# Eight page slots in place of four, more page tiles in the first softmax, and the cache rolls and a bias tile moved

### Which function is being tuned?

```python
z = x @ w_in + b_in                                  # queries, keys, values, gates; 28 blocks of 128 columns and merge gates
# NSA mixer, 8 query heads, 2 kv heads of 64
chunks = kv[:, :, :2]                                # k_cmp, v_cmp of the paged cache, 16 rows to a chunk
hid = gelu(chunks[:-1] @ w1[first half] + chunks[1:] @ w1[second half] + pe_term)
k_cmp, v_cmp = hid @ w2                              # 63 compressed keys of a sample, 15 of the prompt
p_c = masked_softmax(q @ k_cmp + bias)               # over compressed keys
score = p_c summed over heads @ overlap + forced     # which 16 blocks of 64 keys are read
p_s = masked_softmax(q @ k_sel[top blocks] + bias)   # over selected keys
p_w = masked_softmax(q @ k_win + bias)               # over a window of 512
y_nsa = g0 * p_c @ v_cmp + g1 * p_s @ v_sel + g2 * p_w @ v_win
# dilated mixer, 3 groups (window 128, 512, 2048; dilation 1, 4, 16) of 4 heads
y_dil = softmax over groups of the log sums, times each group's attention
x = layer_norm(alpha * x + (gate * (y_nsa @ w_br_nsa) + gate * (y_dil @ w_br_dil)) @ w_o)
x = layer_norm(alpha * x + square(relu(x @ w_ff1)) @ w_ff2)
# outputs: x, the new key and value rows, and each window cache rolled by the 4 new rows
```

### What was edited?

Eight page slots take the place of four. Slots 4 and 5 lie in `qd`, 6 and 7 in `yT`, which are both filled later in the layer. So the load of tile t waits for tile t - 8's transposes (count t - 7), SP loads both halves of the even tiles, POOL those of the odd ones, and eight tiles are asked for at a layer's start. The clearing of `qd` and the eight copies into it move from setup and from z to DVE in group 1, and the output of group 0 is kept in `y_first` (one copy) until group 1, when ACT makes the four copies into `yT` (`keep_y`).

```diff
-PG_SLOTS = 4
+PG_SLOTS = 8
-        pages = sb("pages", [128, PG_SLOTS, 2, 384])
+        pages = sb("pages", [128, 4, 2, 384])
+        qd_flat, y_flat = qd[:, :, :, :, :, :].rearrange("p a b c d e -> p (a b c d e)"), yT[:, :, :].rearrange("p a b -> p (a b)")
+        pg_slot = [pages[:, s] for s in range(4)] + [v[:, 768 * i:768 * i + 768].rearrange("p (s f) -> p s f", s=2) for v in (qd_flat, y_flat) for i in range(2)]
+        y_first = pt[:, 14, :]
...
+                    if t % 2 != 0:
+                        return
-                    if t == 0:
+                    if t < 2:
-                    sp.wait_ge(kst.sem, kst.after(l, t - 3))
+                    if t in (4, 5):
+                        sp.wait_ge(mg_mm.sem, mg_mm.after(l, 0))
+                        sp.sem_inc(sp_steps, 1)
+                    sp.wait_ge(kst.sem, kst.after(l, t - 7))
                     sp.sem_inc(sp_steps, 1)
-                    sp.wait_ge(rg.sem, rg.after(l, max(t - 3, 0)))
+                    sp.wait_ge(rg.sem, rg.after(l, max(t - 7, 0)))
-                    sp.dma_start(pages[0:64, s], page(b, 2 * m)[:, :, 0:3].rearrange(
-                        "o (q s) c h d -> (o q) s (c h d)", s=2)).then_inc(pg_rdy[s].sem, 16)
+                    for h in range(2):
+                        sp.dma_start(pg_slot[s][64 * h:64 * h + 64], page(b, 2 * m + h)[:, :, 0:3].rearrange(
+                            "o (q s) c h d -> (o q) s (c h d)", s=2)).then_inc(pg_rdy[s].sem, 16)
...
-                for t in range(4):
+                for t in range(8):
-                todo += [(Z_TILE + t - 4, load_tile, t) for t in range(4, 20)]
+                todo += [(Z_TILE + t - 8, load_tile, t) for t in range(8, 24)]
...
-                for t in range(20, 25):
+                for t in range(24, 29):
                     load_tile(t)
                 load_kv(3)
-                for t in range(25, 32):
+                for t in range(29, 32):
-                sp.wait_ge(kst.sem, kst.after(l, 29))
+                sp.wait_ge(kst.sem, kst.after(l, 25))
```

```diff
+                def act_keep_cmp(t, b):
+
+                    act.wait_ge(cmpt.sem, cmpt.after(l, t + 1))
+                    A.copy(cmp_cols(t), bank(b).rearrange("p (f n j) -> p f j n", f=4, n=16)).then_inc(t_ev.sem, 1)
+                def keep_y(g, src):
+
+                    o_v = src.rearrange("p (b h q r t) -> p h r q b t", b=4, h=2, q=2, r=2)
+                    for h in range(2):
+                        for r in range(2):
+                            last = A.copy(yT[64 * r:64 * r + 64, 2 * h:2 * h + 2, SEQ + 16 * g:SEQ + 16 * g + 16].rearrange("p q (b t) -> p q b t", b=4),
+                                          o_v[64 * h:64 * h + 64, h, r])
+                    return last
...
+                    if g == 0:
+                        act_keep_cmp(16, 0)
...
+                        act_keep_cmp(17, 1)
+                        act_keep_cmp(18, 0)
+                        regroup(20)
+                        act_keep_cmp(19, 1)
+                        regroup(21)
...
```

```diff
+                    elif k == 6:
+                        sp.wait_ge(hid_mm.sem, hid_mm.after(l, 8))
-                        kv_dma(k, buf[:, 0:1024].rearrange("p (h n) -> p h n", h=4),
+                        kv_dma(k, toep_nsa[k - 6].rearrange("p (h n) -> p h n", h=4),
-                    if b in (0, 2):
+                    if b == 0:
                         sp.wait_ge(hid_mm.sem, hid_mm.after(l, 8))
+                    elif b == 2:
+                        sp.wait_ge(biased.sem, biased.after(l, 4))
+                load_kv(6)
                 load_k(0)
-                load_k(2)
                 gate_unit(3)
-                load_kv(6)
...
+                load_k(2)
```

```diff
-                with act.Fori(0, 4) as j:
-                    act.wait_ge(ff2_mm.sem, ff2_mm.after(l, 4 * j + 1))
-                    act.sem_inc(act_steps, 1)
-                    roll(cache_dil_w2048, d2048_sample, bass.ds(j + 4, 1))
-                roll(cache_dil_w128, d128_sample, slice(0, DB))
+                for j, n in enumerate((1, 4, 8, 11)):
+                    act.wait_ge(ff2_mm.sem, ff2_mm.after(l, n))
+                    roll(cache_dil_w2048, d2048_sample, slice(j + 4, j + 5))
```

More of the change, by code:

```diff
@@ L845, in _ @@
                 load_kv(2)
-                for t in range(20, 32):
+                for t in range(24, 32):
                     load_tile(t)
@@ L1398, in _ @@
                     if g == 0:
-                        for t in range(19, K1_AHEAD):
+                        dve.wait_ge(t_ev.sem, t_ev.after(l, 20))
+                        for t in range(20, K1_AHEAD):
                             keep_cmp(t, t % 2)
@@ L1904, in _ @@
                         page_scores(1, 0)
+                    else:
+                        pe.wait_ge(kp_ev.sem, kp_ev.after(l, 1))
+                        pe.wait_ge(swap.sem, swap.after(l, 1))
+                        for qt in range(2):
+                            for ch in range(4):
+                                for r in range(2):
+                                    rows = slice(64 * r, 64 * r + 64)
+                                    last = mm(bank(2 * r, 16 * (4 * qt + ch), 15), zf[rows, QN + ch, 128 * qt:128 * qt + 128],
+                                              kpT[rows, 0 if ch // 2 == r else 1, 0:15])
+                        last.then_inc(pc_mm.sem, 1)
                     for x in range(2):
@@ L2028, in _ @@
                 last.then_inc(pc_t.sem, 1)
+                fill(4)
                 p_scores(1)
```

188 lines of the change are left out of this document (90 added, 98 removed).

### What does the profiler show before the change?

The page is one execution under the profiler, slowest core; times in us unless marked ns, Lnnn a source line. Parts: engine busy times, 40 slices in busy tenths (PEclk is TensorE's granted clock), DMA queues, the critical chain, the costliest instruction groups (busy, mean ns, idle before and its releaser), DMA issues.

```text
span 1518.6 us, 23928 instructions
## 1 busy us (share of the span) xinstructions
PE 1417.3 (93%) x9098; PEld 1144.1 (75%) x9098; DVE 344.9 (23%) x894; ACT 304.7 (20%) x801; POOL 158.9 (10%) x268
## 2 busy tenths in 40 slices
PE   7999959989989999999999997698999999999996
PEld 4777746767769987777977776576776799777786
DVE  1222041244412211000112222313443222110002
ACT  1112132234310211000121222413432112110003
POOL 2111414100000000000201123340000010000000
PEclk9999989999999999999999999899999999999998
DMA  9896445675663666555845653666756637555544
GB/s 292 239 238 164 131 98 148 206 254 198 207 203 138 206 214 242 188 200 195 253 147 175 179 156 93 145 184 228 239 182 198 244 112 249 193 193 178 186 162 141
DMA packets 212772, 288.39 MB, mean 190 GB/s; under 512 B 14186, under 2 KB 201788, under 8 KB 211388
## 3 DMA queue, kind: packets, MB, share of 16 engines
q1 hardware_dynamic: 193573, 190.25, 41.6%
q10 hardware_dynamic: 9047, 71.53, 12.5%
q0 software_dynamic: 10048, 25.19, 6.2%
HBM read 277.03 MB, written 72.49 MB: 230 GB/s over the span
## 4 chain that ended last, share of the span: by engine, by line
PE 88%; DVE 4%; DMA 4%; ACT 2%; issue 2%; SPq 1%; ACTq 0%; DVEq 0%
PE psum L1595 80%; PE psum L1599 8%; DMA w_ring<-in_w_in 1%; DMA pages<-in_cache_nsa_kv 1%; DMA w<-in_cmp_w 1%; DVE pt L1464 0%; DVE logit L1352 0%; DMA pages<-out 0%; SPq L563 0%; ACT xT L1164 0%; ACT logit L1068 0%; DVE logit L1522 0%; DVE logit L1331 0%; DVE arena L1545 0%; DVE regrouped L1311 0%
## 5 line engine op out<-in xcount | busy, mean ns | idle before, releaser
L1595 PE MATMUL psum<-arena,w_ring 128*128 128x144 f32 (+3 forms) x3584 | 679.5, 352 | 4.0 <-DVE arena L1573 2.3
L1595 PEld LDWEIGHTS psum<-arena,w_ring 128*128 128x128 f32 x3584 | 577.5, 190 | 106.7 <-issue 6.5
L1595 PE MATMUL psum<-xT,w_ring 128*128 128x288 f32 (+1 forms) x1472 | 365.2, 402 | 5.2 <-DMA w_ring<-in_w_in 5.2
L1595 PEld LDWEIGHTS psum<-xT,w_ring 128*128 128x128 f32 x1472 | 267.2, 192 | 79.9 <-issue 12.2
L1573 DVE TENSOR_TENSOR arena<-arena 128x288 f32 x64 | 29.3, 458 | 195.9 <-ACT arena L1176 195.9
L798 POOL DMA_DIRECT2D pages<-in_cache_nsa_kv x64 | 38.3, 598 | 264.0 <-ACT regrouped L917 132.1
L1176 ACT ACTIVATE arena<-psum 128x288 f32<-128x288 f32 x64 | 26.3, 411 | 193.3 <-PE psum L1595 193.3
L1599 PE MATMUL psum<-ident,regrouped 128*128 128x128 f32 x364 | 57.6, 289 | 4.0 <-ACT regrouped L917 2.4
L862 POOL TENSOR_TENSOR arena<-arena 128x144 f32<-128x144 f32 x24 | 11.7, 489 | 444.6 <-DVE arena L1568 443.3
L1261 DVE COPY arena<-psum 128x512 f32<-128x512 f32 x66 | 45.5, 690 | 49.5 <-PE psum L1599 48.2
L1599 PEld LDWEIGHTS psum<-ident,regrouped 128*128 128x128 f32 x364 | 45.4, 150 | 10.1 <-issue 4.2
(11 more groups left out here) (235 smaller groups left out, 1111.9 us busy)
## 6 DMA issues: line engine op xcount, KB each, us to landing
w_ring<-in_w_ff SPq DMA_DIRECT2D x64, 1024.0 KB, 5.4
w_ring<-in_w_in SPq DMA_DIRECT2D x44, 1024.0 KB, 7.0
out<-in_cache_dil_w ACTq DMA_DIRECT2D x8, 1984.0 KB
pages<-in_cache_nsa_kv POOLq DMA_DIRECT2D x64, 192.0 KB, 4.2
pages<-in_cache_nsa_kv SPq DMA_DIRECT2D x64, 192.0 KB, 4.6
w_ring<-in_w_o SPq DMA_DIRECT2D x8, 1024.0 KB, 7.2
out<-in_cache_nsa_win ACTq DMA_DIRECT2D x8, 992.0 KB
arena<-in_cache_dil_w SPq DMA_DIRECT2D x46, 128.0 KB, 4.6
```

Of the source, the lines that this page charges most:

```text
L1595: return T.matmul(out, w, x, start=start, stop=stop, **kw)
```

### What were the times without the change?

| | |
|---|---|
| median of 3 runs | 1523.63 us (1523.35 to 1528.11) |
| profiled execution | 1520.23 us, span 1518.6 us |
| busy | PE 1417.3 us (93%), DVE 344.9 (23%), ACT 304.7 (20%), POOL 158.9 (10%) |
| DMA | 288.39 MB, mean 190 GB/s |
| chain that ended last | PE 88%, DVE 4%, DMA 4%, ACT 2%, issue 2%, SP's queue 1% |
| mean granted clock of PE | 0.979 of full |

### What happened to the run time?

The edit saved 2.6% of the run time.

The changed kernel takes 1485.88 us (median of 4, 1481.74 to 1487.74) beside 1524.54 for the kernel before, a ratio of 0.9742 [0.9721, 0.9764]: 38.7 us faster, where 1486 had been predicted. Its profiled execution, 1487.74 us, is the slowest of those four; that of the kernel before, 1520.23 us, is faster than all four of the runs beside it.

What follows compares the result with a forecast made beforehand. PE is busy 93% of the time, so only its holes count: 20.4 + 12.0 + 7.0 - 2.0 = 37.4 us off the profiled 1520.23 gives 1482.8, plus 3.4 for the median: 1486. Range for 8 in 10: 1474 to 1502.

Steps and rivals of the forecast that it cites:

- A, pages and the first softmax: PE's waits for page loads and first softmax on DVE: gain 10.2 us a layer, 20.4 in all.
- Two tiles bring tile 24 to 217.5: Layer 0: after the value products, tiles 20 and 21 at about 0.9 us each; tile 24 started at 221.98 before.
- B, the small softmax: Prompt's softmax over compressed keys: its 16 products move ahead of the values; gain 6.0 us a layer, 12.0 in all.
- C, the start of layer 1: First w_in block no longer behind rolled copies, lands about 755, layer norm sets the pace: gain 7 us, bounds 0 and 8.
- D, the start of layer 0: 1.57 MB more pages where DMA engines are busiest: 2 us lost, between 0 and 6.
- The weights go out 5 us later; PE's waits name none of them in layer 0, so I take that as covered: Layer 0 start: the weights' delay by the extra pages was taken to cost nothing.
- the stored table: Bias table that ACT stores at layer 0's start; DVE waits 2.65 us for it; its delay was to cost 2 us.
- the rival of held issues: Each of SP's four extra issues a layer held 11.07 us, weights 44 us later: about 1557 us; chance 0.03.
- the rate: Rival: page loads stay bound by DMA rate, gain at pages and first softmax only 4 us a layer: 1498.6; chance 0.15.
- both starts paying: Rival: pages delay both layer starts, layer 1 gains 0 and layer 0 loses 6 us: 1497.2; chance 0.12.
- the halves: Rival: both queues write the same partition half at once, halving 238 GB/s: 1501.2 us; chance 0.06.
- the null case: Rival: PE is sooner at stages waiting for loads that are no sooner, so nothing gained: about 1521; chance 0.04.

Runs made afterwards that it cites:

- the later places: Changed kernel with eight slots, but page tiles 19 to 23 back where PE had them before: 1496.85 us, ratio 0.9821.
- The rolls alone: Kernel before with only the moved cache rolls: 1515.93 us, ratio 0.9947.
- the other one: Profiled execution of the changed kernel, unaltered, run again on one chip with three other kernels; its median there 1488.06 us, ratio 0.9769.
- the later tiles: Changed kernel, but tiles 4 to 7 of layer 0 asked for later: 1482.61 us, ratio 0.9738; on one chip with the changed kernel 1483.92 us.

### Why the prediction held, point by point

**A, pages and the first softmax: right in size, half right in its reason.** 20.1 us measured, 20.4 predicted, with the new wait for tile 30 where it was put: 2.8 us a layer on average, 3 predicted. Tile 24 starts at 221.22, which is 216.8 with the 4.4 us of the start taken off, where 217.5 was predicted. But the step "Two tiles bring tile 24 to 217.5" counted tiles 20 and 21 by the time that they take on PE. Taken alone, the later places cost 12.0 us over both layers, because tile 28, and the window keys and tile 30 behind it on SP, wait for tile 20. The sum came out because it assumed all of these loads early.

**B, the small softmax: right.** 12.4 us measured, 12.0 predicted; the new wait for ACT is 1.53 us, 2.0 predicted, and the full clock behind it came as worked out (4.15 us for 16 instructions).

**C, the start of layer 1: right in size, and in its main reason.** 7.0 us in the stage as cut here, and the gate products follow the row of means by 8.8 us, the layer norm's pace, 9.0 predicted. The rolls alone bring 8.4; the pages take 1.4 back. That the block would land before PE is done was not so: SP reached it too late, and PE waits 0.84 us.

**D, the start of layer 0: wrong in its reason and too small.** The step that failed is "The weights go out 5 us later; PE's waits name none of them in layer 0, so I take that as covered". What was to cost 2 us, the stored table, costs nothing more. DVE waits 0.82 us for it, against 2.65 in the earlier trace rows, mostly because DVE comes to it later; from ACT's store to the end of that wait it is 36.9 us (47.60 to 84.52), against 37.1 before (46.44 to 83.51). The rule of the Trainium skill that was weighed there (DMA: Bandwidth & Descriptors, section Queues, rings and completion order), by which the store would lose nothing, fits these two times; no run here shows the turns themselves.

```profile
84.52 0.41 DVE L1332 COPY arena<-prmc 128x16 f32<-128x16 f32 x4 [0.82 <-DMA toep_scratch<-arena]
```

PE waits for the weights instead, three times in this execution, 1.45 us, and 10.5 us in the other one:

```profile
66.46 8.03 PE L1632 MATMUL psum<-xT,w_ring 128*128 128x288 f32 x32 [0.59 <-DMA w_ring<-in_w_in]
75.12 8.03 PE L1632 MATMUL psum<-xT,w_ring 128*128 128x288 f32 x32 [0.64 <-DMA w_ring<-in_w_in]
...
84.02 4.15 PE L1632 MATMUL psum<-xT,w_ring 128*128 128x288 f32 x16 [0.22 <-DMA w_ring<-in_w_in]
```

SP's timeline shows that they went out at 48.01, 7.1 us later than before (40.91):

```profile
17.90 14.10 SPq L506 DMA_DIRECT2D arena<-const_oh_dil  x1
...
48.01 37.51 SPq L521 DMA_DIRECT2D w_ring<-in_w_in  x6
```

Of the lag, 3.0 us are the constant load, which held SP for 14.10 us, against 11.07 in the earlier trace rows, and 0.9 us were there ahead of it. The four pages more take 5.8 us, and the window keys behind them give 2.6 back (2.2 us, not 4.8). So the rival of held issues had the right queue and the wrong instruction: the new issues went out at 0.9 to 1.3 us each, and an old one ahead of them was held 3 us longer. No cover had been shown for the weights: a wait that is not there says nothing about how much is left before it comes.

Nor do the waits make up the 4.4 us of this stretch. By the same instructions in both profiles, 1.2 us are lost before the first of these waits; the kernel with the rolls alone, whose pages load as before, loses 1.0 there. 2.2 us are lost among the weights. 1.1 us are lost at the end, in the transposes of window keys, of the changed kernel and of the kernel before:

```profile
165.38 2.82 PE L1636 MATMUL psum<-ident,kv_ring 128*128 128x128 f32 x12
```

```profile
162.01 1.53 PE L1599 MATMUL psum<-ident,kv_ring 128*128 128x128 f32 x12
```

The granted clock is 0.52 there, where it was 1.00; in the first profile with the later tiles these 12 take 1.53 us again. So what the loads cost in this execution is near the 2 us of the sum, but by the weights and not by the table, and in the other execution the wait for one block alone is 10.5 us.

**Beside the sum.** The stretch to the end is 2.5 us longer in the changed kernel's profile. The last sums of the layer norm, 16 instructions, take 3.81 us in place of 2.23; the windows around them, of the changed kernel and of the kernel before:

```profile
1465.00:1470.00 5.00, 3.81 (x16) 3.46 (x16) 1.30 (x4) 1.85 (x5) 0.00 (x0) 0.66 0.01 3
```

```profile
1500.00:1503.00 3.00, 2.23 (x16) 2.01 (x16) 1.08 (x3) 1.76 (x5) 0.00 (x0) 1.00 0.02 5
```

The work is the same and the granted clock is 0.66 where it was 1.00. The other 0.9 us lie behind it, 0.7 of them in the last 24 transposes: 5.22 us at a granted clock of 0.53, against 4.50 at 0.62. In eleven of the twelve kernels tried this stretch is 0.7 to 2.5 us longer than before, and in the twelfth, the rolls alone, it is as before. Of the change, it holds the moved load of `dil_k[2]` and the moved rolls, but PE comes to the last layer norm as fast as before; I didn't find what sets the clock there.

The close hit of the median owes something to chance: the profiled executions are 32.6 us apart, 5 less than the sum, for D and the tail, and the medians 38.7, since one profile was taken 4.3 us below its median and the other 1.9 above. Of the rivals, the rate falls as the main thing (A was gained), both starts paying was half true (layer 0 pays, layer 1 only 1.4 us), and the halves and the null case fall.

### What carries over to other kernels?

A load that is asked for in program order on a queue is as early as the latest wait ahead of it on that queue; moving a consumer, here two page tiles, pays through the transfers that it lets go. It is worth little without the free slots (2.9 of 20.1 us), and these bring less than half without it (8.1). When a change adds transfers to a stretch in which the DMA engines are full, ask for the issue times of what stands behind them on the same queue, and for how many microseconds each has to spare; no wait now is no answer. Copies that nothing waits for, like the cache rolls, belong where no load is due: the same moved rolls were worth 8 us alone and 12 with the pages beside them.

### What was not expected of the hardware?

The time of one kernel at the start of layer 0 changed from one execution to the next by 9.7 us (169.08 and 178.80 to the same instruction), with PE's waits for w_in over the whole kernel 2.3 us in one and 10.8 in the other; ten executions of the changed kernel ran from 1481.6 to 1501.7 us, nine of that with the later tiles from 1481.5 to 1485.1. The issue of one constant load (`const_oh_dil`) held SP for 8.2 to 8.6 us in the three profiles with the later tiles, for 11.1 and 11.9 in the two with the page loads of before, and for 12.9 to 14.4 in the nine others, though it stands ahead of the moved loads on that queue. What differs beside it is POOL's queue: there the issues run on to 13, 24 to 25, and 29 us. The order is the same in all 14 profiles; whether POOL's loads are the cause was not tried by itself.
